# Adding 32 gathered V rows on TensorE through diagonal matrices, and moving the gate round to row 104

## The edit

The first 32 V rows (units 0 and 1 of the first gathered tile) are no longer added by VectorE. For each, ScalarE writes a 128x128 diagonal matrix of the row's weights, and TensorE multiplies it with the gathered row into two PSUM banks (two matmuls of 512 columns); these stand in TensorE's order among the last query products (one row after each) and the first U pairs of round 0 (three rows after each pair). VectorE adds the sum from PSUM once, at row 76. The gate round moves from row 84 to row 104 of VectorE's loop, the choices of units 7 to 12 and several ScalarE steps are placed anew, the exponentials of the dense gates go behind U pair 11 instead of 21, and round 1's teams begin 27 and 58 rows after the gate round instead of 31 and 61. The scratch memory for gathers' descriptors is halved.

```diff
-ROUND_ROW = 84
+ROUND_ROW = 104
+PE_ROWS = 32
+QUERY_ROWS = 10
+PAIR_ROWS = 3
+PE_ROWS_ADDED = 76
-LATER_CHOICES = {ROUND_ROW + 1: 7, ROUND_ROW + 6: 8, ROUND_ROW + 12: 9, ROUND_ROW + 18: 10, ROUND_ROW + 24: 11, ROUND_ROW + 90: 12}
+LATER_CHOICES = {72: 7, 105: 8, 111: 9, 117: 10, 123: 11, 174: 12}
-    first = {(0, 1): ROUND_ROW + 1, (1, 0): ROUND_ROW + 31, (1, 1): ROUND_ROW + 61}[r, s]
+    first = {(0, 1): ROUND_ROW + 1, (1, 0): ROUND_ROW + 27, (1, 1): ROUND_ROW + 58}[r, s]
...
+    def with_rows(rows_, kind, *arg):
+        mine = [m for m in rows_ if 0 <= m < PE_ROWS]
+        for m in mine:
+            jobs.append(("diag", (m,), None))
+        add(kind, *arg, by="act")
+        for m in mine:
+            jobs.append(("vrow", (m,), None))
...
-        add("query", n, 0, by="act")
+        with_rows(range(2 * n - QUERY_ROWS, 2 * n - QUERY_ROWS + 1), "query", n, 0)
...
-            add("act", r, n, by="act" if r == 0 else "dve")
+            if r == 0:
+                m = 2 * PH - QUERY_ROWS + PAIR_ROWS * n
+                with_rows(range(m, m + PAIR_ROWS), "act", 0, n)
+            else:
+                add("act", r, n, by="dve")
...
-            if (r, n) == (0, 21):
+            if (r, n) == (0, 11):
                 jobs.append(("gates", (), None))
...
# GpSimd, gather_v
-                if n >= RING:
-                    pool.wait_ge(s_vadd, n - RING + 1)
+                if RING <= n < PE_ROWS + RING:
+                    pool.wait_ge(s_pv, n - RING + 1)
+                elif n >= RING:
+                    pool.wait_ge(s_vadd, n - RING + 1 - PE_ROWS)
# ScalarE
+                if kind == "diag":
+                    m = arg[0]
+                    u, i = divmod(m, TOPK)
+                    act.wait_ge(s_wgt, u + 1)
+                    if m >= 4:
+                        act.wait_ge(s_pv, m - 3)
+                    A.activation(diag[:, m % 4, :], ident[:], ACT.Copy, scale=wgt[:, u % 2, i:i + 1]
+                                 ).then_inc(s_diag, 1)
+                    continue
# VectorE
+            def add_psum_rows():
+                dve.wait_ge(s_pv, PE_ROWS)
+                V.tensor_tensor(acc_rows[0], acc[0], acc_rows[0], ALU.add)
+                fence().then_inc(s_pvd, 1)
...
-                if n == 67:
+                if n == 73:
                     dense_gates()
...
-                if n >= LAG:
+                if LAG <= n < LAG + PE_ROWS and n % TOPK == 0:
+                    weights((n - LAG) // TOPK)
+                    fence().then_inc(s_wgt, 1)
+                if n >= LAG + PE_ROWS:
                     add_row(n - LAG)
+                if n == PE_ROWS_ADDED:
+                    add_psum_rows()
# TensorE
+                if kind == "vrow":
+                    m = arg[0]
+                    if m == 0:
+                        for k in range(2):
+                            pe.wait_ge(free[k], USED[k])
+                    pe.wait_ge(s_diag, m + 1)
+                    pe.wait_ge(s_v[m % RING], 16 * (1 + m // RING))
+                    for half in range(2):
+                        last = T.matmul(ps[:, half, :], diag[:, m % 4, :],
+                                        vrow[m % RING][:, half * 512:(half + 1) * 512], start=(m == 0),
+                                        stop=(m == PE_ROWS - 1))
+                    last.then_inc(s_pv, 1)
+                    continue
...
-    nc = _bacc.Bacc("TRN2", target_bir_lowering=False, num_devices=1, dynamic_dma_scratch_size=8192)
+    nc = _bacc.Bacc("TRN2", target_bir_lowering=False, num_devices=1, dynamic_dma_scratch_size=4096)
```

More of the change, by code:

```diff
@@ L181, in static_jobs @@
             jobs.append(("gelu", (0,), None))
-        add("query", n, 0, by="act")
+        with_rows(range(2 * n - QUERY_ROWS, 2 * n - QUERY_ROWS + 1), "query", n, 0)
         if n:
             add("keys", n - 1, 0, by="act")
-        add("query", n, 1, by="act")
+        with_rows(range(2 * n - QUERY_ROWS + 1, 2 * n - QUERY_ROWS + 2), "query", n, 1)
         if n:
@@ L189, in static_jobs @@
     add("keys", PH - 1, 1, by="act")
-    during = {(0, 2): 1, (0, 12): 2, (0, 26): 3, (1, 4): 8, (1, 11): 9, (1, 20): 10}
+    during = {(0, 0): 1, (0, 6): 2, (0, 13): 3, (0, 22): 4, (1, 1): 9, (1, 8): 10, (1, 17): 11, (1, 25): 12}
     def dense_first_half(r):
@@ L226, in dense_second_half @@
         for n in range(HALF):
+            if r == 0 and n == QUARTER:
+                for u in range(7, 8):
+                    jobs.append(("gelu", (u,), None))
             if r == 0 and n >= QUARTER + 1 and (n - QUARTER) % 2:
@@ L233, in dense_second_half @@
             jobs.append(("expert", (r, n), None))
-    between = {1: 6, 9: 7}
+    between = {7: 8}
     dense_first_half(0)
     gate_round()
-    dense_second_half(0, range(4, 6))
+    dense_second_half(0, range(5, 7))
     dense_first_half(1)
-    dense_second_half(1, range(11, GUNITS))
+    dense_second_half(1, range(13, GUNITS))
     placed, used, n_front, n_score, n_late = [], [0] * 8, 0, 0, 0
@@ L243, in static_jobs @@
     for i, (kind, arg, by) in enumerate(jobs):
-        if kind in ("split", "norm", "scale", "gelu", "gates", "expert", "onehot", "half", "early", "dnorm"):
+        if kind in ("split", "norm", "scale", "gelu", "gates", "expert", "onehot", "half", "early", "dnorm", "diag",
+                    "vrow"):
             placed.append((kind, arg, by, None, None))
@@ L383, in layer @@
         zsq = [pool_mem[:, 4096 + a * D:4096 + (a + 1) * D] for a in range(2)]
+        diag = sb("diag", [P, 4, P])
         iota = sb("iota", [P, NK])
@@ L451, in layer @@
         s_dot, s_gel, s_vadd = sem("dots_done"), sem("gelu_ready"), sem("vrows_added")
+        s_wgt, s_diag = sem("row_weights_ready"), sem("weight_diagonal_ready")
+        s_pv, s_pvd = sem("vrow_in_psum"), sem("psum_rows_added")
         s_blk = [sem(f"blocks_loaded{s}") for s in range(DPAIRS)]
@@ L548, in load_pair @@
                 sp.dma_start(dring[p % DPAIRS], src).then_inc(s_blk[p % DPAIRS], 16)
-            for p in range(HALF + EARLY):
+            for p in range(HALF // 2 + EARLY + 8):
                 load_pair(p)
@@ L554, in _ @@
             sp.dma_start(lnp2[:, 1, :], ln2_b[0].partition_broadcast(P)).then_inc(s_ln, 16)
-            for p in range(HALF + EARLY, 2 * HALF):
+            for p in range(HALF // 2 + EARLY + 8, 2 * HALF):
                 load_pair(p)
@@ L1161, in weights @@
             def weights(u):
+                if 2 <= u < PE_ROWS // TOPK + 2:
+                    dve.wait_ge(s_diag, TOPK * (u - 1))
                 dve.wait_ge(s_exp, u + 1)
@@ L1172, in add_row @@
                 t = u // PH
-                if n == 0:
+                if n == PE_ROWS:
                     dve.wait_ge(s_y, GATHERED)
@@ L1385, in _ @@
             for kind, arg, by, b, n in JOBS:
-                if kind in ("split", "norm", "scale", "gelu", "gates", "onehot", "half", "dnorm"):
+                if kind in ("split", "norm", "scale", "gelu", "gates", "onehot", "half", "dnorm", "diag"):
+                    continue
[11 more added lines that the diff above has]
+                    last.then_inc(s_pv, 1)
                     continue
@@ L1565, in _ @@
                     if a == 0:
-                        pe.wait_ge(s_alpha, 1)
+                        pe.wait_ge(s_pvd, 1)
                         for k in range(4):
```

## The program it belongs to

```python
def _peer(h, w_q, sub_keys, u_tab, v_tab):
    q = (h @ w_q).reshape(b, s, PEER_HEADS, 2, PEER_KEY_DIM)
    scores = jnp.einsum('bshpd,hpnd->bshpn', q, sub_keys)
    top_s, top_i = lax.top_k(scores, PEER_TOPK)
    ...                                   # best 16 of 16 x 16 pairs for each head
    gates = jax.nn.softmax(best_s, axis=-1)
    ...                                   # 8 heads x 16 experts for each token
        act = jax.nn.gelu(jnp.einsum('td,ted->te', xt, u_tab[it]), approximate=False)
        return jnp.einsum('te,ted->td', gt * act, v_tab[it])
...
x = _layer_norm(DEEPNORM_ALPHA * h + ffn, ln2_w[l], ln2_b[l])     # 512 tokens, width 1024, float32
```

## Where the time went without the edit

| what | value |
|---|---|
| time, median of 3 runs (lowest to highest) | 1469.08 us (1467.19 to 1471.04) |
| the profiled execution: its time, its span | 1469.67 us, 1467.9 us |
| TensorE busy | 1341.9 us, 91% of the span |
| VectorE busy | 1157.2 us, 79% |
| ScalarE busy, GpSimd busy | 394.1 us, 662.4 us |
| bytes moved | 444.26 MB, 303 GB/s over the span |
| one V row's addition on VectorE (L1178) | 1282 ns, 256 of them |
| one U row's product on VectorE (L1157) | 1224 ns, 256 of them |

### Profiler output for the unedited kernel

The page is one execution under the profiler, slowest core; times in us unless marked ns, Lnnn a source line. Parts: engine busy times, 40 slices in busy tenths (PEclk is TensorE's granted clock), DMA queues, the critical chain, the costliest instruction groups (busy, mean ns, idle before and its releaser), DMA issues.

```text
span 1467.9 us, 18719 instructions
## 1 busy us (share of the span) xinstructions
PE 1341.9 (91%) x6450; PEld 947.8 (65%) x6450; DVE 1157.2 (79%) x2505; ACT 394.1 (27%) x804; POOL 662.4 (45%) x548
## 2 busy tenths in 40 slices
PE   8999989799999999979999599999999999999900
PEld 6787755488888888867544255578888844444400
DVE  5837256778888899689889998878999888665788
ACT  4224001402120101169410155557541010000010
POOL 2234111353233245620335566645445575666672
PEclk9999999899999999999999799999999999999955
DMA  6411234576878889981599999999899999999995
GB/s 236 151 58 58 104 126 144 187 260 219 310 283 304 289 318 414 413 327 60 203 389 398 393 395 412 405 351 396 332 358 365 415 413 413 414 414 413 412 349 206
DMA packets 118429, 444.26 MB, mean 303 GB/s; under 512 B 11712, under 2 KB 24512, under 8 KB 101952
## 3 DMA queue, kind: packets, MB, share of 16 engines
q0 software_dynamic: 73728, 268.47, 47.9%
q1 hardware_dynamic: 44032, 173.56, 30.9%
q10 hardware_dynamic: 576, 1.05, 0.2%
HBM read 440.94 MB, written 2.10 MB: 302 GB/s over the span
## 4 chain that ended last, share of the span: by engine, by line
DVE 34%; PE 29%; DMA 14%; issue 6%; POOL 6%; DVEq 5%; ACT 4%; ACTq 1%; SPq 0%
DMA big<-in_peer_v_dram,idx 11%; DVE y L1178 9%; DVE big L1157 8%; PE ps L1414 7%; PE ps L1360 7%; PE ps L1343 6%; POOL big L609 3%; DMA big<-in_peer_u_dram,idx 3%; POOL big L599 3%; PE ps L1507 2%; PE ps L1598 2%; DVE work L1040 2%; ACT wr L659 2%; DVE topi L1039 1%; DVE top L1042 1%
## 5 line engine op out<-in xcount | busy, mean ns | idle before, releaser
L599 POOL DMA_INDIRECT big<-in_peer_u_dram,idx x256 | 309.4, 1208 | 535.5 <-DVE dots L1157 429.0
L1178 DVE SCALAR_TENSOR_TENSOR y<-big,wgt,y 128x1024 f32<-128x1024 f32 x256 | 328.2, 1282 | 43.0 <-DMA big<-in_peer_v_dram,idx 38.5
L1157 DVE CUSTOM_DVE_ANT_0 big<-big,xh 128x1024 f32<-128x1024 f32 x256 | 311.8, 1224 | 59.5 <-DMA big<-in_peer_u_dram,idx 37.1
L609 POOL DMA_INDIRECT big<-in_peer_v_dram,idx x256 | 292.1, 1141 | 109.6 <-issue 67.1
L1414 PE MATMUL ps<-big,pool_mem 128*128 128x512 f32 x512 | 224.3, 593 | 0.0
L1343 PE MATMUL ps<-xT,big 128*128 128x256 f32 x960 | 211.1, 380 | 0.0
L1343 PEld LDWEIGHTS ps<-xT,big 128*128 128x128 f32 x960 | 181.7, 190 | 24.3
L1414 PEld LDWEIGHTS ps<-big,pool_mem 128*128 128x128 f32 x512 | 96.7, 190 | 118.6 <-issue 118.6
L1414 PE MATMUL ps<-y,pool_mem 128*128 128x512 f32 x256 | 114.6, 598 | 0.0
L1414 PE MATMUL ps<-xT,pool_mem 128*128 128x512 f32 x256 | 113.5, 593 | 0.0
L1343 PE MATMUL ps<-xT,y 128*128 128x256 f32 x480 | 106.4, 380 | 0.0
(11 more groups left out here) (249 smaller groups left out, 1548.0 us busy)
## 6 DMA issues: line engine op xcount, KB each, us to landing
big<-u_pairs_dram SPq DMA_DIRECT2D x32, 1024.0 KB, 8.0
big<-v_pairs_dram SPq DMA_DIRECT2D x32, 1024.0 KB, 8.0
y<-u_pairs_dram SPq DMA_DIRECT2D x16, 1024.0 KB, 7.8
xT<-u_pairs_dram SPq DMA_DIRECT2D x16, 1024.0 KB, 7.7
y<-v_pairs_dram SPq DMA_DIRECT2D x16, 1024.0 KB, 7.9
xT<-v_pairs_dram SPq DMA_DIRECT2D x16, 1024.0 KB, 8.1
big<-in_w_in_dram SPq DMA_DIRECT2D x24, 512.0 KB, 5.7
pool_mem<-in_peer_w_q_dram SPq DMA_DIRECT2D x12, 1024.0 KB, 7.6
```

The costliest lines, as they stand in the source:

```text
L599: nc.gpsimd.indirect_dma_start(urow[n % RING], None, peer_u2, bass.IndirectOffsetOnAxis(ap=idx[:, u, e:e + 1], axis=0)).then_inc(s_u[n % R ...
L609: nc.gpsimd.indirect_dma_start(vrow[n % RING], None, peer_v2, bass.IndirectOffsetOnAxis(ap=idx[:, u, e:e + 1], axis=0)).then_inc(s_v[n % R ...
L1157: V.tensor_tensor_reduce(out=urow[n % RING], in0=urow[n % RING], in1=xh[:, u // PH * D:(u // PH + 1) * D], scale=1.0, scalar=0.0, op0=ALU. ...
L1178: V.scalar_tensor_tensor(acc_rows[t], vrow[n % RING], wgt[:, u % 2, e:e + 1], acc_rows[t], ALU.mult, ALU.add).then_inc(s_vadd, 1)
```

## Expected

It took TensorE and VectorE to set the gate round's start and full DMA engines the stretch behind it: 1469 + 50 (later round) - 53 (gathers gone) = 1466 us, with 8 chances in 10 between 1449 and 1484 us.

## Measured

Slower: a run takes 1.7% more time than it did.

The changed kernel takes 1495.85 us (median of 8 runs, 1493.24 to 1496.84) against 1470.06 us of the kernel before (8 runs): ratio 1.0174, 95% interval 1.0163 to 1.0186. It is slower by 25.8 us.

A forecast was written before the change was run, and what follows sets the result against it.

The forecast's parts named there:

- 53 us of gathers: Behind the gate round: 40 gathers of 0.52 MB at 397 GB/s, moved ahead of it, leave a DMA-set stretch; 53 us.
- a V row costs TensorE 1.74 us: Ahead of the gate round: four 512-column instructions per V row on TensorE, 1.74 us; 32 rows add 55.7 us.
- the round comes 48 to 52 us later: Gate round's start: 55.7 us of added TensorE work, partly absorbed by its 7.5 us wait for VectorE.
- the sum: Whole kernel: 1469 + 50 - 53 = 1466 us, with the bytes and idle DMA share hardly changed.
- TensorE and VectorE both reach the round at about 690 us: Ahead of the gate round: TensorE, VectorE and the DMA engines all come to it at about 690 us.
- 48 us idle from 1190 to 1445 us: Behind the gate round: TensorE's idle time there, claimed to let it follow the earlier end of the gathers; 48 us.
- 17.5 us of waiting for the first team: Behind the gate round: further TensorE slack, 17.5 us, with the first team starting four rows sooner.
- The danger that the prediction named: TensorE waits for first V rows and diagonals: round 56 us late or more, about 36 of 53 us back, 1489 us.

## Looking back

### Why the prediction was wrong

The forecast was 1466 us, a gate round about 50 us later against 53 us of gathers taken off the stretch behind it. Measured are 1495.85 us, 25.8 us slower than before.

The main cause: the delay was nearly 60 us, and only 35 us of it came back behind the round, for two reasons. The first is TensorE's own work. In the kernel before, the gathered rows ended last, and TensorE had finished about 71 us earlier; in the changed kernel TensorE is on the chain that ends last. From the first V block to the last it needs 680 us (679.7 us in the changed kernel), whatever is left to gather. So the gate round's delay went on to TensorE's end almost whole: the first V block came 59.8 us later (767.4 against 707.6 us), and TensorE's last matmul 50.9 us later (1447.1 against 1396.2 us). Only the tail behind it became shorter, from 71.7 to 45.6 us. The second reason is VectorE's fixed order in that tail, and it makes the larger part of the loss: VectorE waits for TensorE's end before it adds its last 15 V rows. With this one wait put behind the last row the kernel took 1474.92 us, 20.9 us less.

With the V rows on TensorE but the round left at row 84, 40 gathers more behind the round, that stretch took 679.1 us, the same, and the tail 72.9 us; with the V rows on VectorE again and the round at row 104 it took 681.1 us, and the tail 45.7 us. (A V block is one of the pieces of V that TensorE multiplies behind the gate round; the tail is what lies between its last matmul and the end of the span.)

Point by point:

- Right: a V row costs TensorE 1.74 us, 32 rows 55.7 us. Measured: 1.72 us, 54.9 us.
- Nearly right: the round comes 48 to 52 us later. It came 56.9 us later. TensorE also waited 6.4 us for gathered V rows in its fixed order, which the sum had at nothing; 54.9 - 7.5 + 6.4 is 53.8 us, and the last 3 us stay open.
- Right: TensorE and VectorE both reach the round at about 690 us (VectorE at 681.6, TensorE at 696.8 us), with the DMA engines full ahead of it. Either half of the change alone delays it as far: the V rows alone with the round at row 84 to 697.2 us, the round at row 104 alone to 702.0 us. With V rows of 32 columns instead of 1024 (the other columns left out of the sum) it began at 687.8 us, only 9 us earlier. That kernel lost 42.5 us to waits for diagonals and rows, so it doesn't give the rows' price by itself; but VectorE reached row 104 at 680.1 us there and at 681.6 us in the changed kernel, so, as an estimate that no run shows, a faster TensorE would have begun the round at about 684 us. Doing the rows on TensorE didn't shorten the way to the round; it moved work from VectorE, for which TensorE had waited 7.5 us before the change, onto TensorE, which had only these 7.5 us to spare.
- Wrong, the step that failed: that the 53 us of gathers, taken off a stretch that the DMA engines set, come back whole, and that TensorE can follow because it has 48 us idle from 1190 to 1445 us and 17.5 us of waiting for the first team (the first step that makes round 1's gate matrix). These 48 us lay behind TensorE's last matmul at 1396.8 us; from 1190 us to there it had no gap. The only slack of note inside was the wait for the first team, of which 9 us came back (and not through the team's earlier rows: with the round at row 84 and the teams where they had been, the wait fell to 7.4 us as well). A DMA share of 1.00 said that the transfers were full, not that TensorE waited for them: the blocks came in time, and the gathers of rows took what was left. The rows did wait for the transfers, so the 53 us were not nothing: with the V rows on TensorE in both kernels, the round at row 104 instead of 84 took 25.2 us off (1521.02 to 1495.85 us), and 46.1 us with VectorE's wait for TensorE's end behind its last row (1474.92 us).
- Wrong by the same step: the tail. The sum let the rows end 53 us sooner, and had no term for what they wait for. But VectorE's order holds the scale of the dense output at row 272 of 288. It came there ahead of TensorE, stood for 24.3 us, and had 15 V rows left to add afterwards. With the scale behind row 287 the kernel took 1474.92 us, 20.9 us less, and the tail was 25.7 us. In the kernel before this order cost nothing, since VectorE came to row 272 after TensorE's end.
- The danger that the prediction named, a round 56 us late of which only 36 us come back, 1489 us, is what happened: 59.8 us late, 35.0 us back (8.9 us from the team's wait, 26.1 us from the tail). It stood behind the forecast, which gave a slower kernel 33 chances in 100, because the idle time was read from one long stretch. That its 36 us agree is partly luck: it laid them to full stretches of TensorE, and 26.1 us came from the tail, which it did not name.

The sum as it should have been read: 59.8 us later, 8.9 us of the team's wait regained, and of a tail of 71.7 us at most 46 us as far as was tried, with the row order as it stood 26.1 us. That leaves 24.8 us lost in the spans, and about 5 us lost in the best order that was tried.

The Trainium skill's page "Perfetto Trace Analysis", section Optimization Strategy, says to look for an engine's gaps within the timestamps of the regime of interest, where a regime is a stretch with one most-contended engine. This case agrees: a busy share of 81% (206.8 of 255 us) over a stretch held one regime with no gap and another with no TensorE work at all.

### What to carry to other kernels

Before idle time of an engine is spent, find where in the stretch it lies: idle time behind an engine's last instruction is a tail, and where the engine's work has no gaps, a delay ahead of it goes through to its end. How much of the tail can be given up for it depends on the work that waits for that end: here 26.1 us of 71.7, and 46.0 us with one wait moved. A DMA share of 1.00 beside a full TensorE doesn't say which of the two sets the time; take away some transfers on paper and ask whether any matmul would start earlier. And when a change turns around which of two engines finishes first, look again at the places where the one waits for the other in a fixed order: a wait that cost nothing before cost 21 us here.

### What the runs showed that was not expected

TensorE's stretch behind the round took 679 to 681 us in five kernels whose gathers behind the round differed by 40 transfers of 0.52 MB, beside DMA engines at 0.94 to 1.02 of their time: full DMA queues didn't slow the streamed blocks enough to stop it. And GpSimd, which issues U and V gathers in turn, stood 50.5 us in the changed kernel until TensorE, in its own order, had emptied buffers of the ring of V rows:

```profile
POOL big L635 <- PE ps L1444: 50.5, 13, 8.4
```

This did not hold the U rows back against the kernel before: by 520 us GpSimd had issued 65 U gathers, against 60 there; from 420 us on it waited 24.3 us for VectorE's products of U rows, against 55.5 us, as VectorE had no additions to make. From 420 to 520 us the DMA engines' share was 0.80, and 0.83 before: 41 gathers were issued against 31, but TensorE, busy with V rows, took fewer U pairs, and 8.4 MB of streamed blocks were moved against 14.8 MB.
